# Products with rounded weights first in each unit, and the last attention begun after three units of latent projections

### What is the reference?

```python
def _mixer_inputs(h, tabs, w_in, q_norm_w, kv_norm_w, w_uq, w_ukv):
    p = h @ w_in                                   # q, k, v of 8 heads of 128, and the latents
    ...
    c_q = _rmsnorm(p[..., o3:o4], q_norm_w)        # 384 wide
    c_kv = _rmsnorm(p[..., o4:o5], kv_norm_w)      # 256 wide
    q_mla = heads(c_q @ w_uq, MLA_HEADS)
    kv = heads(c_kv @ w_ukv, MLA_HEADS)
    ...

def _diff_attend(q, k, v, lam):                    # 8 heads, 256 queries, 512 keys
    s1, s2 = ...                                   # scores of the two halves of each head
    w = jax.nn.softmax(s1, axis=-1) - lam * jax.nn.softmax(s2, axis=-1)
    return jnp.einsum('bhqk,bhkd->bhqd', w.astype(v.dtype), v)

def _softmax_attend(q, k, v, scale):               # 8 latent heads, the same sizes
    p = jax.nn.softmax(s, axis=-1)
    return jnp.einsum('bhqk,bhkd->bhqd', p.astype(v.dtype), v)

x = x + g1 * (_merge_heads(o_da, o_mla, subln_w[l], lambda_init) @ w_o[l])
x = x + g2 * _conv_ffn(h2, w_up[l], conv_w[l], conv_b[l], w_down[l])
```

### What does the change do?

The loop over a unit is split: first all products of its rounded weights, after a wait for the rounding alone; then, after a wait for the rest, the products of the rests. Blocks that mix transposed columns (`n_turned`) keep their order and wait for both ahead. `x_uq` and `x_ukv` are cut into four jobs each, taken in turn, and the attention's side line begins after the first of each, that is after three units. The gaps between the steps of a differential head go from 3, 3, 3, 3, 2, 2, 2, 2 to 4, 4, 4, 4, 3, 2, 2, 2 units. Every second rest in `x_k0` to `x_v1` is computed on GpSimd in place of VectorE, and the squares of the head outputs move from ScalarE to VectorE. The latent heads' weights and their transposes share one buffer, and the buffers that the latent projections still read are moved apart. The same new order stands in the programs of all engines; the diff is cut to its core.

```diff
@@ -190,8 +190,8 @@
         ("x_tail", t["w_in_2"][0], KD, [[(3072, 512)], [(3584, 192)]]),
         ("ctx_ukv", t["w_ukv_2"][0], KR // P, ukv),
         ("x_q0", t["w_in_2"][0], KD, blocks_of(0, BLK)),
-        ("x_uq", t["w_uq_2"][0], QR // P, uq),
-        ("x_ukv", t["w_ukv_2"][0], KR // P, ukv),
+        *((f"x_u{n}{b}", t[f"w_u{n}_2"][0], K // P, [part[b]])
+          for b in range(4) for n, K, part in (("q", QR, uq), ("kv", KR, ukv))),
         ("x_k0", t["w_in_2"][0], KD, blocks_of(1024, BLK)),
         ("x_v0", t["w_in_2"][0], KD, blocks_of(2048, BLK)),
         ("x_q1", t["w_in_2"][0], KD, blocks_of(BLK, BLK)),
@@ -391,7 +391,7 @@
 
 
         cqhi, cqlo = at("cqhi", 122, [P, 3, S], F32R), at("cqlo", 125, [P, 3, S], F32R)
-        ckhi, cklo = at("ckhi", 128, [P, 2, S], F32R), at("cklo", 130, [P, 2, S], F32R)
+        ckhi, cklo = at("ckhi", 20, [P, 2, S], F32R), at("cklo", 22, [P, 2, S], F32R)
         x_lat, junk_lat_x = at("x_lat", 132, [P, NT, QR + KR]), at("lat_junk_x", 137, [P, QR], BF16)
         atab = at("atab", 204, [P, 2 * NT * HALF])
         axial = atab[:, :].rearrange("p (a t d) -> p a t d", a=2, t=NT)
@@ -399,15 +399,15 @@
         krot = at("krot", 52, [P, NT, P])
         qnT, qrT = at("qnT", 106, [P, LH, S]), at("qrT", 114, [P, LH // 2, S])
         qdaT = at("qdaT", 154, [P, AH, S])
-        pl = [at(f"pl{i}", kb_, [P, 2 * S]) for i, kb_ in enumerate((118, 122, 126, 16))]
-        pTl = [at(f"pTl{i}", kb_ + 2, [P, 2 * S]) for i, kb_ in enumerate((118, 122, 126, 16))]
+        pl = [at(f"pl{i}", kb_, [P, 2 * S]) for i, kb_ in enumerate((118, 120, 16, 18))]
+        DA_GAP = (4, 4, 4, 4, 3, 2, 2, 2)
         MLA_ORDER, MLA_PHASE = (0, 3, 1, 2), (0, 2, 2, 0)
         mla_bank = [psS[:, 0, :], psS[:, 1, :], psT[:, :], psM[:, :]]
         mix_l, mix_d = at("mix_l", 130, [P, NT, LH * P]), at("mix_d", 118, [P, NT, AH * P])
         p1 = [at(f"p1_{tt}", kb_, [P, 2 * S]) for tt, kb_ in enumerate((106, 112))]
         p2 = [at(f"p2_{tt}", kb_ + 2, [P, 2 * S]) for tt, kb_ in enumerate((106, 112))]
         wT = [at(f"wT_{tt}", kb_ + 4, [P, 2 * S]) for tt, kb_ in enumerate((106, 112))]
-        da_junk = [at(f"djunk{tt}", kb_, [P, P], BF16) for tt, kb_ in enumerate((20.5, 20.75))]
+        da_junk = [at(f"djunk{tt}", kb_, [P, P]) for tt, kb_ in enumerate((20.5, 21))]
         da_scores = [[psS[:, 0, :], psS[:, 1, :]], [psT[:, :], psM[:, :]]]
 
 
...
@@ -474,9 +474,17 @@
         }
 
         room_after = {("mix_b", 0): f"v_b{DH - 2}", ("mix_b", 4): "late_b", ("mix_a", 0): "gates_a", ("hb", 0): "out_a",
-                      ("hx", 0): "out_b", ("h2", 0): "out_d", ("mix_d", 0): "x_v1"}
+                      ("hx", 0): "out_b", ("h2", 0): "out_d", ("mix_d", 0): "x_v1", ("ck", 0): "ctx_ukv"}
 
         LATE = {name: 1 for name in ("cq", "ck", "lat", "da", "h2", "out")}
+
+        BESIDE_ATTENTION = ("x_k0", "x_v0", "x_q1", "x_k1", "x_v1")
+
+        def by_pool(u):
+            return units[u].block.job in BESIDE_ATTENTION and u % 2 == 1
+
+        def split_of(u):
+            return split_p if by_pool(u) else split
 
         def pairs_of(name):
             return (turns[name][1] + 1) // 2
@@ -569,11 +577,13 @@
                 whi_u = whi[:, j, 0:unit_.nk * width].rearrange("p (k n) -> p k n", k=unit_.nk)
                 wlo_u = wlo[:, j, 0:unit_.nk * width].rearrange("p (k n) -> p k n", k=unit_.nk)
                 banks = lin_bank[block.bank]
-                yield from pe.wait_ge(split, u)
+                yield from pe.wait_ge(rounded, u)
                 if K0 == 0 and (block.job, block.number) in before_in_bank:
                     left = before_in_bank[block.job, block.number]
                     for emptied in emptied_by(left):
                         yield from pe.wait_ge(emptied, (left.job, left.number))
+                if n_turned:
+                    yield from pe.wait_ge(split_of(u), u)
                 for i in range(unit_.nk):
                     k = K0 + i
                     if demand:
@@ -586,8 +596,11 @@
                         for c in range(2):
                             wide = banks[c].rearrange("p (a s) -> p a s", a=2)
                             nc.tensor.matmul(wide, whi_u[:, i, c * P:(c + 1) * P], both[:, :, k, :], start=first, stop=False)
-                        for c in range(2):
-                            ins = nc.tensor.matmul(banks[c][:, 0:S], wlo_u[:, i, c * P:(c + 1) * P], xhi[:, k, :], start=False, stop=last)
+                        continue
+                    if not n_turned:
+                        for tt in range(NT):
+                            for x_part, begins in ((xhi, first), (xlo, False)):
+                                nc.tensor.matmul(banks[tt][:, 0:width], x_part[:, k, tt * P:(tt + 1) * P], whi_u[:, i, :], start=begins, stop=False)
                         continue
                     for c in range(n_turned):
                         out = banks[c // 2][:, (c % 2) * S:(c % 2 + 1) * S]
@@ -598,13 +611,22 @@
                         ins = nc.tensor.matmul(out, wl, xhi[:, k, :], start=False, stop=ends)
                     rest = width - n_turned * P
                     for tt in range(NT if rest else 0):
-                        out = banks[1][:, tt * S:tt * S + rest] if n_turned else banks[tt][:, 0:rest]
+                        out = banks[1][:, tt * S:tt * S + rest]
                         xh, xl = xhi[:, k, tt * P:(tt + 1) * P], xlo[:, k, tt * P:(tt + 1) * P]
                         wh, wl = whi_u[:, i, n_turned * P:width], wlo_u[:, i, n_turned * P:width]
-                        begins, ends = first and (tt == 0 or not n_turned), last and (tt == 1 or not n_turned)
+                        begins, ends = first and tt == 0, last and tt == 1
                         nc.tensor.matmul(out, xh, wh, start=begins, stop=False)
                         nc.tensor.matmul(out, xh, wl, start=False, stop=False)
                         ins = nc.tensor.matmul(out, xl, wh, start=False, stop=ends)
+                if not n_turned:
+                    yield from pe.wait_ge(split_of(u), u)
+                for i in range(0 if n_turned else unit_.nk):
+                    k, ends = K0 + i, unit_.last and i == unit_.nk - 1
+                    for n in range(2):
+                        if block.across:
+                            ins = nc.tensor.matmul(banks[n][:, 0:S], wlo_u[:, i, n * P:(n + 1) * P], xhi[:, k, :], start=False, stop=ends)
+                        else:
+                            ins = nc.tensor.matmul(banks[n][:, 0:width], xhi[:, k, n * P:(n + 1) * P], wlo_u[:, i, :], start=False, stop=ends)
                 ins.then_inc(*lin.mark(u))
                 yield from pe_ada(u)
 
...
@@ -850,7 +872,7 @@
                 for i in range(2):
                     nc.tensor.matmul(da_scores[tt][i], qdaT[i * HALF:(i + 1) * HALF, h, q], kdaT[i * HALF:(i + 1) * HALF, h, :],
                                      start=True, stop=True).then_inc(*da_p.mark((tt, h, "scores", i)))
-                yield from pauses(3 if h < AH // 2 else 2)
+                yield from pauses(DA_GAP[h])
                 yield from pe.wait_ge(da_d, (tt, h, "weights"))
                 for c in range(4):
                     ins = nc.tensor.transpose(first[:, c * P:(c + 1) * P], p1[tt][:, c * P:(c + 1) * P], ident[:, :])
...
@@ -957,9 +979,6 @@
             yield from pe_linear("ctx_ukv", (ckhi_c, cklo_c), "ck_c", False, 2)
             yield from pe_linear("x_q0", (hxhi, hxlo), "hx", finish=pe_finish_rope)
             yield from pe.drain(pe.side)
-            yield from pe_linear("x_uq", (cqhi, cqlo), "cq", False, 2, finish=pe_finish_uq)
-            yield from pe_linear("x_ukv", (ckhi, cklo), "ck", False, 2, finish=lambda block: pauses(1))
-            yield from pe.drain(pe.post)
 
             def attention():
                 yield from abreast(pe, [pe_latent(i) for i in MLA_ORDER], 4)
@@ -969,7 +988,12 @@
                 for n in range(2):
                     yield from pe_turn("mix_d", n)
                     yield PAUSE
-            pe.side.append(attention())
+            for b in range(4):
+                yield from pe_linear(f"x_uq{b}", (cqhi, cqlo), "cq", False, 2, finish=pe_finish_uq)
+                yield from pe_linear(f"x_ukv{b}", (ckhi, cklo), "ck", False, 2, finish=lambda block: pauses(1))
+                if b == 0:
+                    yield from pe.drain(pe.post)
+                    pe.side.append(attention())
             yield from pe_linear("x_k0", (hxhi, hxlo), "hx", finish=pe_finish_rope)
             yield from pe_linear("x_v0", (hxhi, hxlo), "hx", finish=lambda block: pauses(1))
             yield from pe_linear("x_q1", (hxhi, hxlo), "hx", finish=pe_finish_rope)
...
@@ -1336,18 +1360,12 @@
                         yield from act.wait_ge(da_p, (tt, h - 1, "turned"))
                     nc.scalar.activation(p[:, :], da_scores[tt][i], ACT.Exp, bias=low[:, i:i + 1], scale=HALF ** -0.5,
```

(100 more changed lines are left out.)

7 lines of the change are left out of this document (2 added, 5 removed).

### What did one profiled run look like?

How to read it: one execution, slowest core, us unless ns; L and a number is a source line. 1 busy time by engine, 2 the same in 40 slices (tenths; PEclk the granted TensorE clock), 3 DMA queues, 4 the chain that set the end, 5 groups by cost and what they waited for, 6 DMA issues and landing times.

```text
span 3341.6 us, 42521 instructions
## 1 busy us (share of the span) xinstructions
PE 3229.8 (97%) x17130; PEld 2742.5 (82%) x17130; DVE 2184.8 (65%) x2995; ACT 1486.2 (44%) x1936; POOL 199.2 (6%) x279
## 2 busy tenths in 40 slices
PE   7999999999999999999999998999897999999998
PEld 5888887888888888888888787887666988888786
DVE  6787778776666666666666656555656776677444
ACT  6434544454444434444444455443444444444343
POOL 1100001100000000000000100000021000000000
PEclk9999999999999999999999999999998999999999
DMA  7887667877677777777676766643444566666764
GB/s 256 269 255 237 184 198 231 315 234 252 208 243 223 227 224 218 224 224 224 217 229 209 234 201 188 178 136 96 125 151 133 170 187 188 192 189 189 235 194 158
DMA packets 470405, 688.96 MB, mean 206 GB/s; under 512 B 26272, under 2 KB 311968, under 8 KB 468928
## 3 DMA queue, kind: packets, MB, share of 16 engines
q1 hardware_dynamic: 435584, 551.89, 52.8%
q0 software_dynamic: 34624, 134.35, 12.7%
HBM read 673.55 MB, written 12.60 MB: 205 GB/s over the span
## 4 chain that ended last, share of the span: by engine, by line
PE 89%; DVE 5%; ACT 3%; issue 1%; DMA 1%; POOL 0%; SPq 0%; ACTq 0%; DVEq 0%; POOLq 0%
PE lin L588 24%; PE lin L605 15%; PE lin L607 15%; PE lin L606 15%; PE lin L590 12%; DVE wlo L1574 2%; ACT whi L988 1%; PE psS L712 1%; PE psS L734 1%; PE lin L596 1%; PE psS L552 1%; PE lin L598 1%; PE lin L597 1%; PE psM L627 1%; PE psS L818 0%
## 5 line engine op out<-in xcount | busy, mean ns | idle before, releaser
L1574 DVE TENSOR_TENSOR wlo<-raw,whi 128x1024 fp32r<-128x1024 f32 (+2 forms) x1056 | 1281.5, 1215 | 1047.0 <-ACT whi L988 1043.1
L988 ACT ACTIVATE whi<-raw 128x1024 fp32r<-128x1024 f32 (+2 forms) x1056 | 1106.9, 1049 | 1405.0 <-PE lin L607 796.3
L588 PE MATMUL lin<-h_both,whi 128*128 128x512 f32 x1280 | 402.0, 395 | 0.0
L590 PEld LDWEIGHTS lin<-h_both,wlo 128*128 128x128 f32 x1280 | 240.4, 188 | 56.8
L588 PE MATMUL lin<-hb_both,whi 128*128 128x512 f32 x896 | 286.6, 401 | 0.0
L1665 DVE SCALAR_TENSOR_TENSOR acc_x<-raw_ada,csil,acc_x 128x512 f32<-128x512 f32 x360 | 268.2, 745 | 0.3 <-DMA raw_ada<-in_w_ada 0.3
L605 PE MATMUL lin<-whi,ha_both 128*128 128x512 f32 x640 | 257.7, 403 | 4.4 <-DVE ha_both L1604 4.4
L590 PE MATMUL lin<-h_both,wlo 128*128 128x256 f32 x1280 | 251.4, 278 | 0.0
L607 PE MATMUL lin<-whi,ha_both 128*128 128x512 f32 x640 | 250.8, 392 | 0.0
L606 PE MATMUL lin<-wlo,ha_both 128*128 128x512 f32 x640 | 250.2, 391 | 0.0
L588 PE MATMUL lin<-hk_both,whi 128*128 128x512 f32 x768 | 246.2, 402 | 0.0
(11 more groups left out here) (532 smaller groups left out, 5725.9 us busy)
## 6 DMA issues: line engine op xcount, KB each, us to landing
raw_ada<-in_w_ada POOLq DMA_DIRECT2D x192, 512.0 KB, 5.2
raw<-in_w_up SPq DMA_DIRECT2D x176, 512.0 KB, 3.5
raw<-in_w_in_b SPq DMA_DIRECT2D x160, 512.0 KB, 4.6
raw<-in_w_in_a SPq DMA_DIRECT2D x128, 512.0 KB, 3.9
raw<-in_w_kv SPq DMA_DIRECT2D x128, 512.0 KB, 4.4
raw<-in_w_in SPq DMA_DIRECT2D x88, 512.0 KB, 3.7
raw<-in_w_down SPq DMA_DIRECT2D x88, 512.0 KB, 4.8
raw<-in_w_mem_kv SPq DMA_DIRECT2D x64, 512.0 KB, 4.8
```

The costliest lines, as they stand in the source:

```text
L588: nc.tensor.matmul(wide, whi_u[:, i, c * P:(c + 1) * P], both[:, :, k, :], start=first, stop=False)
L590: ins = nc.tensor.matmul(banks[c][:, 0:S], wlo_u[:, i, c * P:(c + 1) * P], xhi[:, k, :], start=False, stop=last)
L988: return nc.scalar.activation(out, in_, ACT.Copy)
L1574: nc.vector.tensor_tensor(wlo[:, j, 0:n], raw[:, u % RAW_SLOTS, 0:n], whi[:, j, 0:n].bitcast(F32), ALU.subtract).then_inc(*split.mark(u))
```

### How long did it take before?

| | before |
|---|---|
| median of 3 runs | 3344.14 us (3341.68 to 3345.21) |
| profiled execution's own time | 3342.88 us |
| its span | 3341.6 us |
| granted TensorE clock, mean | 0.987 |
| TensorE matmul busy | 3229.8 us (97%) |
| VectorE busy | 2184.8 us (65%) |
| ScalarE busy | 1486.2 us (44%) |
| GpSimd busy | 199.2 us (6%) |
| chain that ended last: TensorE, VectorE, ScalarE | 89%, 5%, 3% |

### What was expected?

TensorE was taken to bound the kernel, busy 3,230 of 3,342 us. Terms 15 + 4 + 4 + 2 + 7 = 32 us, less 2 for GpSimd and VectorE, gave 3,314 us, between 3,300 and 3,331.

### What happened to the run time?

Run time stayed within half a per cent, down by 0.37%.

| | before | changed |
|---|---|---|
| median (6 runs each, same chip) | 3343.24 us | 3331.47 us |
| lowest to highest | 3340.37 to 3346.24 | 3325.96 to 3335.29 |
| ratio, 95% interval | | 0.9963 [0.9950, 0.9976] |
| span of the profiled execution | 3341.6 us | 3324.7 us |
| mean granted TensorE clock in it | 0.987 | 0.991 |

The change gives 11.8 us. Single executions of the changed kernel differ by up to 9.3 us.

The account below looks back on a forecast made before the run.

Parts of the forecast that it names:

- the attention would end four units sooner, inside out_l: End of the last attention, 24 us before out_d: starting nine units earlier, five spent on gaps, ends it 20 us sooner; 15 us counted.
- longer gaps would shorten the waits for wT: TensorE's waits for wT, 12.9 us in seven: the longer gaps shorten them, 4 us counted.
- waiting for the rest in mid-unit: Linear products: removes most of the ten waits for wlo, 9.5 and 6.7 us, as half a unit covers a rest; 7 us.
- the order itself costs nothing: Matmuls inside a unit: 512-column ones come every 0.23 us, 256-column ones every 0.12 us, as in mixed order; no cost.
- The clock (4 us counted): Stretch around the attention's end, granted clock 0.83, first out_d matmuls every 0.43 us against 0.23 before: 4 us to win.
- The latent stretch (2 us counted): Latent units, 6 us idle in 46 at a clock of 0.93: attention beside them wins perhaps 2 us.
- GpSimd in VectorE's way (2 us counted): GpSimd takes 20 rests off VectorE; 2 us taken back from the sum for the two in each other's way.
- My way to a slower kernel: Early attention catches up with x_v0, x_v1; TensorE waits for VectorE slowed by GpSimd in 40 units: 3,360 us; slower 0.04.

### Why the forecast had the side right and the size wrong

**The main cause of the measured gain is the earlier start of the last attention, with the longer gaps that came with it.** The change takes 11.8 us off (3343.24 to 3331.47 us, ratio 0.9963 [0.9950, 0.9976]). With all of it kept but the start moved back behind all latent units, and the gaps of before, 3.8 us are left (ratio 0.9991 [0.9982, 1.0000]); with the old order of products put back and the early start kept, 7.4 us (0.9977 [0.9968, 0.9985]). So some 8 us come from the start and 3 to 4.5 us from the order of products; the new order alone in the kernel before gave 3.2 us (0.9993 [0.9984, 1.0002]), which by itself is not clear of no difference. These shares are rough, as the interval of the change itself reaches from 8 to 17 us, and the start was never tried without its longer gaps. By the granted clock of the runs, the early start pays mostly through TensorE's clock: the mean over the runs of span x (1 - granted clock) is 41.0 us before, 41.3 with the late start, 40.4 with the new order alone, but 34.4 in the changed kernel and 34.9 in the one with the early start and the old order. The rest of the span fell by 6.8 us in all (3302.0 to 3295.2), of which the order has 3.3 to 5.4 and the start 1.2 to 3.2. This split is an attribution by means over 6 to 23 runs, and an upper bound for the clock, since a low clock also counts while TensorE idles; single executions scatter too much to show it (the profiled ones had a mean clock of 0.989 with the late start and 0.988 with the early start and the old order, the reverse of the means). I had forecast 30 us, 3,314 us, with a range that ended at 3,331 us. Of its terms, 25 us lay in the attention's stretch (15 for the tail, 4 for the clock, 4 for the waits for `wT`, 2 for the latent units), where the trace shows 7.2.

**The step that failed first: the attention would end four units sooner, inside out_l, and so give 15 us of the tail.** The attention's last steps, after out_l has run out, took 24 us; 16 units of out_l with an attention step beside each took 4.7 us each (74.6 of the 98.7 us); I concluded that an attention four units ahead would end inside out_l and counted 15 us for the tail. But a step without a linear unit beside it takes only as long as its own work, and a pause takes nothing, so the 24 us held more than five steps. Counted from the code, the attention had 67 steps and 56 units beside it, so 11 were left over; the change makes it 72 steps (five longer gaps) and 65 units (nine more), so 7 are left. Four steps sooner was right, inside out_l was not. The tail went from 24.1 to 10.2 us, but half of it had been work: TensorE was busy for 12.3 of the 24.1 us and idle for 11.8, and is now busy for 4.6 and idle for 5.6. So 6.2 us of idle time went where I had counted 15, and the latent units took 2.7 us back. The work did not vanish: the same 1,494 matmuls run between the first latent unit and out_d, some 30 of them moved ahead of out_l, which made that part 8.0 us longer and out_l with its tail 15.2 us shorter. The stretch as a whole lost 3.7 us of idle time and 3.5 us of busy time, the latter at 0.97 granted against 0.95. One part of the sum was also counted twice: I took the tail's matmuls at full clock, 8 us, from its 24 to say that 16 could go, but at a mean granted clock of 0.74 they took 12.3 us, so about 4 of the 16 us were the clock's, and for the clock around the tail I added 4 us more.

**Fewer steps left over are not enough by themselves.** The kernel before, with every gap cut to two units, also has 7 steps left over and out_l with its tail 11.4 us shorter, yet it took 3345.81 us against 3344.11 (1.0001 [0.9992, 1.0010]). Its span without the clock's part is 3.4 us shorter, and the clock took 45.1 us in place of 41.0: a wait of 6.2 us for the softmax weights appeared ahead of out_l and the waits for `wT` in psM rose from 12.9 to 15.4 us. The early start takes the same four steps off the end with the gaps longer, and the clock takes 34.4 us. That the short gaps cost clock through these waits is my reading; no run held the clock still.

**Failed: longer gaps would shorten the waits for wT (4 us counted).** TensorE's waits for `wT`, the transposed softmax weights of the differential heads, with the second lane's bank psM as target, were 12.9 us in seven before and 12.9 us in eight after. The gap lies between the scores and the transposes of a head, and the wait lies after the transposes. The chain of the changed kernel shows what holds it (start us, us, what):

```profile
2489.64 0.60 DVE x L1738
2490.24 1.21 DVE stats L2126 x2
...
2491.47 0.23 DVE stats L2129
...
2491.72 0.30 ACT p L1361
...
2492.31 0.86 ACT p L1361 x3
2493.17 0.50 ACT wT L1012
...
2493.71 1.16 PE psM L885 x8
```

ScalarE can copy `wT` of the second lane only after the exponentials of the first lane's next head, which wait for VectorE's maxima (`stats`) of scores made in the same unit: the first lane's next scores come gap + 2 steps after its last, the second lane's transposes gap + 2 steps as well, whatever the gap; the two fall into one unit because the second lane runs two steps behind the first. With the lanes three units apart in place of two these waits fell from 12.9 to 1.2 us. That gave no time (3334.51 us against 3344.11 before, ratio 0.9967, as the change itself): the waits for the weights `p` rose from 1.1 to 11.4 us, and one more step was left over at the end. Even with the cause rightly found, 4 us would have been too much.

**Half right: waiting for the rest in mid-unit (7 us counted).** The waits for the rest did go, but where TensorE had caught up, the rounding itself came late: 16.2 us of waits became 10.3 with the new order alone, 5.9 us less, and the first unit's wait 0.9 us less.

**Failed, though small: the order itself costs nothing.** I took it from even cadences, 0.23 us for 512 columns and 0.12 us for 256. Groups of eight of each are slower than two of each in turn by about 1 us in 446 us of up (445.9 to 446.9 us) and 0.9 us in 884 us of the second layer's q, k and v blocks, where TensorE never idles. The kernel with the old order put back shows neither. That takes about 2 of the 7 us back.

**The clock (4 us counted) was worth more than counted.** By the means over the runs it takes up to 6.6 us less of the span (41.0 to 34.4), about as much as all the rest together (6.8). In the attention's stretch of the two traces it shows as 3.5 us of busy time, at 0.97 granted against 0.95; for this term I had looked only at the 47 us ahead of out_d, where it was 0.83 before and is 0.93 now.

**The latent stretch (2 us counted) gave nothing**: its 40.3 us had 6.1 us idle; with the attention among the latent units they are 70.3 us with 8.7 us idle. TensorE has new waits there, 3.0 us for `pl` of the latent heads and one of 3.6 us for `stage_c` where the longest was 2.7.

**GpSimd in VectorE's way (2 us counted) cost no time that shows.** With VectorE computing all rests again the changed kernel took 3333.07 us against 3344.11 before (0.9968, against 0.9963 with GpSimd). My way to a slower kernel, the attention catching up with the projections and VectorE late in each unit, did not come about: the waits for `stage_c` are 4.3 us in all, 4.7 before.

### What carries over to other kernels?

A side line that overruns its main line is to be counted in steps left over, not in microseconds of its tail: drained steps run at their own speed, and what can be won in the tail is its idle time, not its length. Shortening the gaps to pull the steps in gave nothing here; starting earlier and lengthening them did. Work taken out of a tail comes back elsewhere, so compare stretches that hold the same instructions and split the difference into idle time, busy time and the clock over all runs, since a single trace was up to 5.5 us off its kernel's median here. When a wait is named by the engine that ended it, look at what that engine did just before: here it was the other lane's softmax, and moving the lanes apart only moved the wait.

### What did the runs show of the hardware that was not expected?

With GpSimd computing rests beside it, two of VectorE's operations with two inputs in SBUF took longer on average: 1,145 ns in place of 752 (`p`, 128x512) and 1,370 in place of 692 (`stage_c`), while its reductions from PSUM stayed at 682 against 683 ns and its own rests at 1,225 ns. The averages mix two kinds. Seven of the nine `p` took 0.75 us as ever; the other two began while a GpSimd rest ran, and both ended some 0.55 us after it. Where `p` began first, it kept its 0.75 us and the GpSimd rest took 2.77 us in place of 2.40 (start us, us; GpSimd, then VectorE):

```profile
2338.58 2.40 POOL L2454 TENSOR_TENSOR wlo<-raw,whi 128x1024 fp32r<-128x1024 f32 x1 [4.46 <-ACT whi L1012]
...
2394.31 2.77 POOL L2454 TENSOR_TENSOR wlo<-raw,whi 128x1024 fp32r<-128x1024 f32 x1 [4.36 <-ACT whi L1012]
```

```profile
2338.85 2.67 DVE L2136 SCALAR_TENSOR_TENSOR p<-p,stats,p 128x512 f32<-128x512 f32 x1
...
2394.09 0.75 DVE L2136 SCALAR_TENSOR_TENSOR p<-p,stats,p 128x512 f32<-128x512 f32 x1
```

The Trainium skill, SBUF — State Buffer, section "SBUF: two separate sides", says that VectorE and GpSimd arbitrate for one port pair as an exclusive lock, taken by a VectorE operation with two SBUF inputs against a GpSimd operation that reads SBUF; the durations here agree with that. GpSimd took 2,444 ns for a rest that VectorE does in 1,225 ns:

```profile
L2454 POOL TENSOR_TENSOR wlo<-raw,whi 128x1024 fp32r<-128x1024 f32 x19 | 46.4, 2444 | 116.9 <-ACT whi L1012 116.9
```

So 20 rests moved off VectorE cost GpSimd some 49 us of work and gave VectorE back about 24 us, less what its other operations lost. The Trainium skill, GPSIMD Engine Reference, section "3.1 Elementwise — side-by-side cycle accounting", gives 4,497 ns against 2,293 ns for an fp32 `tensor_tensor` of 2,048 elements, a ratio of 1.96; here it is 2.00 at 1,024.

Matmuls of 512 and of 256 columns grouped eight by eight ran a little slower than in alternating pairs, 446.9 us against 445.9 for up, about 0.2%. Why, was not tried.

Less idle time did not mean a higher mean granted clock: with every gap of the kernel before cut to two units the rest of the span fell by 3.4 us, and the clock took 4.1 us more. Whether the way in which the idle time is spread does that was not tried by itself.
